# Moving the second half of a triangular inverse from the activations' buffer to a slot of the weight ring

### What does this kernel compute?

```python
proj = h @ w_in
qkv, z, a, b = jnp.split(proj, [3 * W, 4 * W, 4 * W + H], axis=-1)
qkv = jax.nn.silu(causal_depthwise_conv(qkv, conv_w))
...
a_mat = jnp.where(strict, jnp.einsum('bhncd,bhnsd->bhncs', kb, kc) * decay, 0.0)
sol = lax.linalg.triangular_solve(a_mat, rhs, left_side=True, lower=True, unit_diagonal=True)
...
o = rms_norm_2(o, o_norm) * jax.nn.silu(z.reshape(B, L, H, GDN_DV))
return o.reshape(B, L, W) @ w_out
```

### What does the change do?

Groups 2 and 3 of the inverse work in the high and low buffers of ring slot 1 (109 modulo 3), after chunk 109 has been used. Chunk 112 uses that slot next, so its high part waits until both groups have ended. The orders of TensorE, ScalarE and VectorE are rearranged throughout the stage to go with it. `hi(112)`, `hi(113)`, `lo(112)` and `lo(113)` move behind the second inverse; no operation is added or dropped. The core of the diff:

```diff
+INV_AFTER = C0["gdn"] + 15
+INV_SLOT = INV_AFTER % RING
...
-                return [xflat[:, 2048 * (g - 2) + 512 * i:2048 * (g - 2) + 512 * i + 512] for i in range(4)]
+                own = (whi, wlo)[g - 2][INV_SLOT]
+                return [own[:, 512 * i:512 * i + 512] for i in range(4)]
...
 (VectorE, inv_0)
                 if g >= 2:
-                    L.wait_ge(s_w, full(C0["gdn"] + 16))
+                    L.wait_ge(s_w, full(INV_AFTER))
...
 (ScalarE, hi)
+                if c == INV_AFTER + RING:
+                    L.wait_ge(s_id[2], 10)
+                    L.wait_ge(s_id[3], 10)
...
 (TensorE, the sums of squares)
             sums(0)
-            to(104, 0)
             sums(1)
+            to(104, 1)
+            sums(2)
+            to(104, 2)
+            sums(3)
             to(105, 0)
-            sums(2)
-            sums(3)
             sums(4)
             sums(5)
+            to(105, 2)
             sums(6)
             sums(7)
-            to(105, 3)
+            to(106, 0)
             rw_T()
...
 (TensorE, end of the first inverse and start of the second)
-            to(110, 3)
+            inv_c(1)
+            inv_x(1, 6)
             inv_x(0, 6)
-            inv_x(1, 6)
-            to(111, 0)
+            inv_r(1)
+            to(110, 2)
             inv_f(0)
             inv_t(0)
             inv_f(1)
-            inv_c(1)
+            inv_t(1)
+            to(110, 3)
+            inv_0(3)
             inv_y(0)
-            inv_t(1)
-            inv_r(1)
+            inv_y(1)
...
 (VectorE, late solves)
-            sol(5)
             sol(4)
+            sol(5)
+            lo(112)
+            lo(113)
+            sol(7)
             sol(6)
-            sol(7)
```

### Where does the old version spend its time?

The page is one execution under the profiler, slowest core; times in us unless marked ns, Lnnn a source line. Parts: engine busy times, 40 slices in busy tenths (PEclk is TensorE's granted clock), DMA queues, the critical chain, the costliest instruction groups (busy, mean ns, idle before and its releaser), DMA issues.

```text
span 912.4 us, 13085 instructions
## 1 busy us (share of the span) xinstructions
PE 889.8 (98%) x5254; PEld 774.7 (85%) x5254; DVE 631.8 (69%) x1039; ACT 524.1 (57%) x848; POOL 44.0 (5%) x72
## 2 busy tenths in 40 slices
PE   6999999999999999999999999999999999999997
PEld 5887888888888888888888888999989897898885
DVE  5986686765666566557656556679697767776774
ACT  5889453454454677636444434556446656737782
POOL 0063000000000000000000000000013310000000
PEclk9999999999999999999999999999799999999999
DMA  7451456535654544446555654554231041564411
GB/s 255 147 184 48 143 184 248 185 139 184 231 185 142 182 164 155 143 158 217 179 194 175 229 186 139 188 170 154 66 139 73 3 160 47 165 236 178 172 60 47
DMA packets 61677, 142.67 MB, mean 156 GB/s; under 512 B 5296, under 2 KB 7344, under 8 KB 61616
## 3 DMA queue, kind: packets, MB, share of 16 engines
q1 hardware_dynamic: 61616, 141.83, 45.4%
HBM read 140.77 MB, written 1.05 MB: 155 GB/s over the span
## 4 chain that ended last, share of the span: by engine, by line
PE 91%; DVE 3%; ACT 2%; SPq 1%; issue 1%; POOL 1%; DMA 0%; DVEq 0%; ACTq 0%; POOLq 0%
PE ps L491 87%; PE ps L499 4%; ACT arena L1378 1%; SPq L3619 1%; POOL arena L3533 1%; ACT whi L1378 1%; DVE wlo L2311 0%; ACT xhl L1378 0%; DMA pint<-rel_bias_table_dram 0%; DVE X L2311 0%; DVE sub L2311 0%; DVE arena L2317 0%; DVE st L2317 0%; DVE arena L2311 0%; DVE xhl L2311 0%
## 5 line engine op out<-in xcount | busy, mean ns | idle before, releaser
L2311 DVE TENSOR_TENSOR wlo<-raw,whi 128x2048 fp32r<-128x2048 f32 (+3 forms) x136 | 299.6, 2211 | 125.6 <-ACT whi L1378 125.3
L1378 ACT ACTIVATE whi<-raw 128x2048 fp32r<-128x2048 f32 (+3 forms) x136 | 250.6, 1851 | 169.5 <-PE ps L491 152.0
L491 PE MATMUL ps<-xhl,whi 128*128 128x512 f32 (+3 forms) x928 | 218.1, 347 | 0.0
L491 PE MATMUL ps<-whi,xhl 128*128 128x512 f32 (+2 forms) x528 | 167.6, 385 | 3.0 <-DVE xhl L2317 1.4
L491 PEld LDWEIGHTS ps<-xhl,whi 128*128 128x128 f32 (+2 forms) x928 | 152.7, 189 | 14.4 <-DVE xhl L2317 0.8
L491 PE MATMUL ps<-whi,oth 128*128 128x512 f32 x416 | 164.6, 396 | 0.0
L491 PE MATMUL ps<-whi,otl 128*128 128x512 f32 x416 | 162.4, 390 | 0.0
L491 PE MATMUL ps<-wlo,oth 128*128 128x512 f32 x416 | 162.2, 390 | 0.0
L491 PE MATMUL ps<-xhl,wlo 128*128 128x256 f32 x720 | 141.0, 282 | 0.0
L491 PEld LDWEIGHTS ps<-xhl,wlo 128*128 128x128 f32 x720 | 117.8, 189 | 11.2
L491 PEld LDWEIGHTS ps<-whi,xhl 128*128 128x128 f32 x528 | 98.5, 189 | 20.6 <-DVE wlo L2311 3.8
(11 more groups left out here) (145 smaller groups left out, 835.0 us busy)
## 6 DMA issues: line engine op xcount, KB each, us to landing
raw<-mlp_w_in_dram SPq DMA_DIRECT2D x32, 1024.0 KB, 5.3
raw<-mlp_w_out_dram SPq DMA_DIRECT2D x32, 1024.0 KB, 4.9
raw<-gdn_w_in_dram SPq DMA_DIRECT2D x16, 1024.0 KB, 5.4
raw<-moba_w_qkv_dram SPq DMA_DIRECT2D x12, 1024.0 KB, 5.4
raw<-kv_w_dram SPq DMA_DIRECT2D x8, 1024.0 KB, 5.6
raw<-fox_w_in_dram SPq DMA_DIRECT2D x8, 1024.0 KB, 5.3
raw<-mla_w_o_dram SPq DMA_DIRECT2D x4, 1024.0 KB, 5.5
raw<-moba_w_o_dram SPq DMA_DIRECT2D x4, 1024.0 KB, 6.0
```

Of the source, the lines that this page charges most:

```text
L491: return eng.matmul(o, l, r, start=start, stop=True, skip_group_check=True)
L1378: return eng.activation(o, i, f, **kw)
L2311: return eng.tensor_tensor(o, a, b, f)
```

### How long did it take before?

| what | value |
|---|---|
| median of 3 runs | 912.09 us (910.25 to 915.65) |
| profiled execution: its time, its span | 914.14 us, 912.4 us |
| PE busy | 889.8 us (98%) |
| VectorE (DVE) busy | 631.8 us (69%) |
| ScalarE (ACT) busy | 524.1 us (57%) |
| share of PE in the chain that ended last | 91% |

### What was expected?

The prediction took TensorE, busy for 98% of the span, to bound the kernel. Its terms, 4 + 2.5 - 3, made about 3.5 us less, so 908.5 us, between 902 and 915 us.

### Faster or slower?

About level: a run takes 0.35% less time than it did.

| | before | after |
|---|---|---|
| median | 913.53 us (20 runs, 910.25 to 916.91) | 909.74 us (20 runs, 909.12 to 912.12) |
| ratio of after to before | | 0.9965 (95% interval 0.9955 to 0.9975) |
| span of the profiled execution, mean granted clock | 912.4 us, 0.991 | 907.8 us, 0.999 |

The account below looks back on a forecast made before the run.

Parts of the forecast that it names:

- Step 1: At the burst of sums of squares: spreading them between projection quarters wins 4 us of 5 lost to waiting and low clock.
- the supposed wait: In the burst of 48 tiny matmuls: at least 2.3 of its 7.96 us are TensorE waiting.
- Step 2: At the start of the second inverse: own operands let it start earlier, projection quarters fill the place; 2.5 us won.
- The feared lack of fillers: In the first inverse: short of two fillers, it starves at half clock; with uncovered solves, 918 us; slower had chance 0.19.
- Step 3: In the late solves: splits of the second and third output chunks, about half of 6.3 us covered, cost 3 us.
- The sum: Over the whole stage: 4 + 2.5 - 3, so about 3.5 us less.

### Why was the prediction right, and where a step of it was wrong?

**The main cause.** The kernel is 0.35% faster (913.5 to 909.7 us) because TensorE keeps its clock through the sums of squares. Before, 48 one-column matmuls stood in one burst of 7.96 us. Some 2 to 3 us into it the granted clock fell to 0.50, the lower of the two levels, and stayed there for about 10 us, 4.7 us of them over ordinary projections: 5.1 us of clock. After, the sums stand in groups of 8 and 16 between projection quarters, the clock is 1.00 throughout, and the kernel gains 4.7 us from the first sums to the transposes behind them. With this early half alone, the second inverse and all orders behind it as before, the kernel took 909.49 us (ratio 0.9963), the same as the whole change (0.9965). That the burst is what lowers the clock is shown by the smallest edit: with the burst broken up on TensorE alone in the kernel before, the clock stayed at 1.00 there and the kernel took 911.11 us (0.9982). With the burst left whole and everything from the first inverse on changed, the low clock was there again (0.53 over 643 to 654 us) and the kernel took 915.56 us, a wait of 1.17 us where the two orders meet included. With the burst put back into the changed kernel on TensorE alone it took 918.67 us, but this is no price of the burst: a wait of 3.49 us cut the burst in two there, and the clock fell in that wait.

The single executions fit this. Of 26 executions of the kernel before, 22 had a mean clock of 0.991 to 0.994 and spans of 910.4 to 912.8 us; three had 0.997 and spans of 907.7 to 907.9 us, which is what the changed kernel takes (907.8 us in its profile, at 0.999); one lay between. In which stretch those three kept their clock is not shown.

The Trainium skill, "TensorE: Matmul & The Clock Gate", section "What's actually happening", says that the array's clock is throttled by default and released by activity, and lists two states, a half and a full clock. The trace agrees with the two states: whole stretches stand at 0.50 or 1.00. The same page of the Trainium skill, in the section "HAM oscillation — how this bites in real kernels", tells of the clock falling in idle gaps. Here it fell in a burst in which the profile shows TensorE busy and waiting for nothing.

**Step 1, breaking up the sums wins 4 us: right in size, wrong in its split.** The prediction took 2.3 us of the slow burst for waiting and 2.9 us for a low clock. The profile shows no wait in it. Sums that pass at 0.1 us each at full clock passed at 0.2 us after it fell, so both parts are the clock: 5.1 us of clock, 4.7 us of lead. That the supposed wait came out at the size of a clock loss was luck. Comparing the burst's pace with eight matmuls elsewhere showed that it was slow, and not why; the clock cut by single microseconds would have.

The prediction also left out what follows the sums. With the burst broken up on TensorE alone in the kernel before, the clock stayed up, but only about half the gain reached the end: the edit had used up the quarter that covered the making of the decay factors, and the lead fell from 4.4 to 3.1 us in two waits. The early half of the change, with its orders of all three engines, gives the whole.

**Step 2, the slot wins 2.5 us at the second inverse: right in size.** The lead grows from 5.0 to 7.2 us there, although TensorE waits 0.67 and 0.78 us for ScalarE's copies a little later in this inverse, where the kernel before waits 0.33 us at most. Before, the clock had fallen to 0.76 over 715 to 722 us, with waits; after, it is 1.00 and TensorE is busy 6.86 of 7 us. Not all of the 2.2 us need the slot: with the early half alone, where the waits stayed and the clock happened to hold in the profile, the lead still grew by 0.7 us there. The feared lack of fillers in the first inverse did not show: TensorE is busy for all 25 us from 690 to 715 us.

**Step 3, making the high and low parts of the second and third output chunk (the splits) among the late solves costs 3 us: the size was near by luck, the mechanism was wrong.** The lead does shrink by 2.4 us in the late solves. But with the two late chunks split for only 8 of 2048 columns the kernel took 909.67 us, the same as with full splits. The splits are hidden because the solves were rearranged, a pair of heads ahead of the other; in the solves' old order full splits cost 5.2 us (916.02 against 910.78 us), most of it one wait of 3.18 us and the low clock behind it. The price is in the arrangement: the solves take 10.6 us with two output quarters in them, where the old order needs 8.2. That old order with the splits of 8 columns is no better in total (910.78 us), as the last output transpose then waits 2.39 us for the normalization. What an order of solves wins is taken back at the next link of the chain from the solves to the output.

**The sum** of 3.5 us thus met the measured 3 to 4 us, in part by luck: the gain of the sums was sized from a wait that was none, and the loss in the late solves came from their order and not from the splits. The slot's own part is near zero: what is won at the second inverse is lost in the late solves. And 3.5 of 912 us are 0.4%, so by its own sum the prediction should have given "within 0.5%", as it came out, the greater chance, and not "faster by over 0.5%".

Open: the slot's orders were not run without a disturbing join, so that they add nothing is shown by the difference (909.49 against 909.74 us, each known to about 1 us), not by a run of their own. Why the clock of the kernel before stays higher in a few executions was not traced.

### What carries over to other kernels?

Look at the granted clock in cuts of a microsecond wherever many tiny matmuls stand together: a busy TensorE can still run at half clock, and the work behind pays as well. Spread such bursts between full matmuls, and see that the engines that feed them and the work that covers what follows go along: where they did not, half of the gain turned into waits here. When a part of a schedule is kept and another put back, look at the join first: two of the eight runs here measured their own join.

### What was not expected of the hardware?

The clock fell without idle time: over 48 one-column matmuls with a 128x128 weight load each (PE and PEld busy 9.00 of 9.00 us at clock 0.50). Groups of 16 that took 1.84 us with projections on either side kept it at 1.00. The same burst does not always lower it at the same point: it fell after some 2.5 us in the kernel before and after some 3 us where only the work from the first inverse on was changed, but 32 such matmuls in one row passed in 3.77 us at 1.00 in the changed kernel with the burst put back, whose TensorE had the same work up to there. Nor does the same wait: at the start of the second inverse a wait of 1.04 us on VectorE came with a clock of 0.76 over 715 to 722 us in the kernel before, one of 1.05 us with 0.76 where only the burst was broken up, and one of 1.05 us with 1.00 in the profile of the early half alone, a profile from one of only two of its twelve executions with a mean clock of 0.999.
